# Variances of three norms as columns, their root and inverse on two columns, the inverse spread by products with the identity

### What does this kernel compute?

```python
def _rmsnorm(x, g):
    xf = x.astype(jnp.float32)
    y = xf * lax.rsqrt(jnp.mean(xf * xf, axis=-1, keepdims=True) + NORM_EPS)
    return (y * g.astype(jnp.float32)).astype(x.dtype)

def layer_norm(x, g, b):
    x32 = x.astype(jnp.float32)
    mu = jnp.mean(x32, axis=-1, keepdims=True)
    xc = x32 - mu
    var = jnp.mean(xc * xc, axis=-1, keepdims=True)
    y = xc * lax.rsqrt(var + EPS) * g.astype(jnp.float32) + b.astype(jnp.float32)
    return y.astype(x.dtype)
```

### What does the change do?

For norms 2, 4 and 6 the squares become the weights and one column of ones is streamed: 16 products of one column in place of 8 of 256, and two columns of sums (one for each half of the tokens) in place of a 128x256 tile. Root and reciprocal work on these two columns. Two products then spread them: a column, broadcast over 128 columns as weights, times the identity gives the inverse of 128 tokens in all partitions. VectorE multiplies by this from PSUM. Of the 8 unread products, 2 stand ahead of the spreading and 2 behind it. Norm 0 stays.

```diff
--- before.py
+++ after.py
@@ -204,6 +204,7 @@
         turned1 = rows1b[:, 1024:1040].rearrange("p (a k) -> p a k", a=2)
         turned2 = rows1b[:, 1040:1072].rearrange("p (a l k) -> p a l k", a=2, l=2)
         eps_col = misc[:, 63:64]
+        inv_dev = misc[:, 60:62]
 
         def K(name, parts=P):
             at, n = CONST[name]
@@ -1054,7 +1055,12 @@
             def square_sum(n, a):
                 pe.wait_ge(S("sq_ready"), 4 * plain(n) + a + 1)
                 for c in (2 * a, 2 * a + 1):
-                    last = mmul(ps[:, 2, 0:T], K("ones"), sq[:, T * c:T * c + T], start=(c == 0), stop=(c == C - 1))
+                    if n == 0:
+                        last = mmul(ps[:, 2, 0:T], K("ones"), sq[:, T * c:T * c + T], start=(c == 0), stop=(c == C - 1))
+                        continue
+                    for tt in range(TT):
+                        last = mmul(ps[:, 2, tt:tt + 1], sq[:, T * c + P * tt:T * c + P * tt + P], K("ones")[:, 0:1],
+                                    start=(c == 0 and tt == 0), stop=(c == C - 1), skip_group_check=True)
                 if a == 3:
                     last.then_inc(S("sq_mm"), 1)
 
@@ -1079,7 +1085,13 @@
                     for a in range(4):
                         square_sum(n, a)
                 if n:
-                    idle_products(7, 8)
+                    idle_products(7, 2)
+                    pe.wait_ge(S("inv_ready"), plain(n))
+                    for tt in range(TT):
+                        last = mmul(ps[:, 3, P * tt:P * tt + P], inv_dev[:, tt:tt + 1].to_broadcast([P, P]), ident,
+                                    start=True, stop=True)
+                    last.then_inc(S("inv_mm"), 1)
+                    idle_products(7, 2)
 
             def turn_pair(n, a):
 
@@ -1741,7 +1753,8 @@
             def std(n):
 
                 act.wait_ge(S("sq_mm"), plain(n) + 1)
-                func(st[:, :], ps[:, 2, 0:T], ACT.Sqrt, bias=eps_col, scale=1.0 / D).then_inc(S("std_ready"), 1)
+                dst, src = (inv_dev, ps[:, 2, 0:TT]) if n else (st[:, :], ps[:, 2, 0:T])
+                func(dst, src, ACT.Sqrt, bias=eps_col, scale=1.0 / D).then_inc(S("std_ready"), 1)
 
             def gain(n):
 
@@ -2114,8 +2127,14 @@
                 if n >= 5:
                     center(n)
                 dve.wait_ge(S("std_ready"), plain(n) + 1)
-                link(V.reciprocal(st[:, :], st[:, :]))
-                for ins in pairs(hT if n < 4 else xT, st[:, :], ALU.mult):
+                if n:
+                    V.reciprocal(inv_dev, inv_dev).then_inc(S("inv_ready"), 1)
+                    dve.wait_ge(S("inv_mm"), plain(n))
+                    by = ps[:, 3, 0:T]
+                else:
+                    link(V.reciprocal(st[:, :], st[:, :]))
+                    by = st[:, :]
+                for ins in pairs(hT if n < 4 else xT, by, ALU.mult):
                     ins.then_inc(S("xn_ready"), 1)
 
             def normalise_x(n):
```

### What does the profiler show before the change?

One profiled execution on the slowest core, in us unless ns is written; L12 is line 12 of the kernel. 1 busy time (PEld: TensorE's weight loads), 2 busy tenths in 40 slices (PEclk: granted clock), 3 DMA queues, 4 the chain that ended last, 5 costly groups with the idle time before them and its releaser, 6 DMA issues.

```text
span 2188.3 us, 31075 instructions
## 1 busy us (share of the span) xinstructions
PE 1778.1 (81%) x13285; PEld 1112.9 (51%) x13285; DVE 445.4 (20%) x1063; ACT 396.9 (18%) x907; POOL 0.6 (0%) x5
## 2 busy tenths in 40 slices
PE   7989999899999988998987565656789975756657
PEld 5868665568576655686844121211577641212214
DVE  3242211123633111225211000000234310000002
ACT  3131311122623111234211000000223210000001
POOL 0000000000000000000000000000000000000000
PEclk9999999999999999999999787787999998786878
DMA  9867899986647999843499999999933799999996
GB/s 358 276 252 266 324 394 394 383 241 229 220 147 313 364 395 396 300 135 135 173 351 420 421 421 422 421 422 421 351 136 112 280 413 421 421 421 421 421 422 273
DMA packets 185024, 716.00 MB, mean 327 GB/s; under 512 B 28428, under 2 KB 95928, under 8 KB 114360
## 3 DMA queue, kind: packets, MB, share of 16 engines
q1 hardware_dynamic: 184172, 713.48, 83.5%
q10 hardware_dynamic: 716, 0.53, 0.1%
HBM read 826.16 MB, written 1.05 MB: 378 GB/s over the span
## 4 chain that ended last, share of the span: by engine, by line
PE 57%; DMA 34%; DVE 4%; SPq 2%; ACT 1%; issue 1%; DVEq 0%; ACTq 0%
DMA ring<-in_w 27%; PE ps L1002 19%; PE ps L1429 7%; PE ps L1352 7%; DMA ring<-in_moe_w_up 5%; PE ps L1362 3%; PE ps L1470 3%; PE ps L1380 3%; PE ps L1336 2%; PE ps L979 2%; PE ps L1144 2%; SPq L823 1%; DMA ring<-in_ada_w 1%; PE ps L1071 1%; PE ps L1186 1%
## 5 line engine op out<-in xcount | busy, mean ns | idle before, releaser
L1429 PE MATMUL ps<-ring,ptb 128*32 128x512 f32 x1936 | 318.8, 809 | 204.4 <-DMA ring<-in_w 190.7
L1429 PEld LDWEIGHTS ps<-ring,ptb 128*32 128x32 f32 x1936 | 84.1, 142 | 426.3 <-issue 410.9
L1470 PE MATMUL ps<-ring,pb 128*32 128x512 f32 x1024 | 141.7, 708 | 73.8 <-DMA ring<-in_w 72.5
L1002 PE MATMUL ps<-xT,ring 128*128 128x256 f32 (+2 forms) x640 | 145.0, 385 | 1.0 <-ACT xT L1758 0.4
L1002 PEld LDWEIGHTS ps<-xT,ring 128*128 128x128 f32 (+2 forms) x640 | 116.5, 185 | 29.0 <-issue 8.6
L1470 PEld LDWEIGHTS ps<-ring,pb 128*32 128x32 f32 x1024 | 37.9, 127 | 170.3 <-issue 167.7
L2531 DVE TENSOR_TENSOR kT<-pb,ps 128x1024 f32<-128x1024 f32 x8 | 9.8, 1221 | 536.2 <-ACT pb L1948 536.2
L1002 PE MATMUL ps<-oT,ring 128*128 128x256 f32 x512 | 114.0, 381 | 2.0 <-DVE oT L2288 1.1
L1002 PE MATMUL ps<-hT,ring 128*128 128x256 f32 x480 | 106.3, 384 | 1.3 <-ACT hT L1758 1.3
L1352 PE MATMUL ps<-ring,vt 128*32 128x256 f32 x1536 | 92.6, 400 | 15.4 <-DMA ring<-in_moe_w_up 13.6
L1002 PEld LDWEIGHTS ps<-oT,ring 128*128 128x128 f32 x512 | 96.2, 190 | 15.6 <-DVE oT L2288 2.0
(11 more groups left out here) (463 smaller groups left out, 1945.4 us busy)
## 6 DMA issues: line engine op xcount, KB each, us to landing
ring<-in_w SPq DMA_DIRECT2D x370, 1024.0 KB
ring<-in_moe_w_gate SPq DMA_DIRECT2D x96, 1024.0 KB
ring<-in_moe_w_up SPq DMA_DIRECT2D x96, 1024.0 KB
ring<-in_moe_w_down SPq DMA_DIRECT2D x96, 1024.0 KB
ring<-in_ada_w SPq DMA_DIRECT2D x48, 1024.0 KB
ring<-in_diff_w_in SPq DMA_DIRECT2D x12, 1024.0 KB
ring<-in_w_o SPq DMA_DIRECT2D x8, 1024.0 KB
ring<-in_ple_gate_w SPq DMA_DIRECT2D x8, 1024.0 KB
```

The source lines that it names most:

```text
L1002: last = mmul(o, l, r, start=start, stop=stop)
L1429: last = mmul(ps[32 * j:32 * j + 32, 2 * a + h, :], xg[:, k, 32 * j:32 * j + 32], w[j][2 * k2 + h], start=(k == 0), stop=(k == C - 1))
L1470: last = mmul(ps[32 * j:32 * j + 32, 6 + h, :], hidT2[:, c, 32 * j:32 * j + 32], w[j][2 * c2 + h], start=(c == 0), stop=(c == C - 1))
```

### How long did it take before?

| | before |
|---|---|
| time, median of 3 runs | 2194.75 us (2192.29 to 2197.65) |
| the profiled execution's own time | 2190.09 us |
| its span in the trace | 2188.3 us |
| mean granted TensorE clock | 0.896 |
| PE busy | 1778.1 us, 81% |
| DVE busy | 445.4 us, 20% |
| ACT busy | 396.9 us, 18% |
| chain that ended last | PE 57%, DMA 34%, DVE 4%, ACT 1% |

### Did it help?

Change in run time: +0.19%.

The kernel after takes 2200.61 us (median of 20 executions, 2195.43 to 2204.60) against 2196.44 us of the kernel before in the same comparison. The ratio is 1.0019 with an interval of 1.001 to 1.0027, that is +4.2 us (2.2 to 5.9). Its profiled execution, the slowest of the twenty, spans 2202.8 us at a mean granted clock of 0.895.

A forecast was written before the change was run, and what follows sets the result against it. The prediction took an engine-to-engine chain to bound the kernel at the three norms. Per norm 0.8 us won met 0.8 us lost, with perhaps 0.2 us hidden at norm 6: no difference, 2194.5 us, range 2191 to 2198.5.

The forecast's parts named there:

- The chain of root, reciprocal and first multiplication: At norms 2, 4 and 6: multiplication starts about 1.6 us after the sum instead of 2.4, 0.8 us won per norm.
- The narrow sum: Sum of squares at each norm: 32 records take about 4.3 us against 3.5 for sixteen wide, 0.8 us lost per norm.
- All terms: Gains and losses over the three norms: about zero at norms 2 and 4, -0.2 us at norm 6; between -2 and +3.
- The strongest way to slower: Sum at each norm: 32 weight loads don't overlap, 0.25 us per record, sum 8 us, some 3.7 us lost per norm, 2206 us.

### Why was the prediction wrong?

The forecast was no difference, 2194.5 us with a range of 2191 to 2198.5; measured were 2200.61 us and a ratio clear of one. Of the 6.1 us between them, 1.7 are the kernel before itself, whose median was 2194.75 us of three executions when the forecast was made and 2196.44 of twenty afterwards. The main cause is TensorE's clock: sums of squares made of one-column products let it fall to half (1.2 of 2.4 GHz) at each of the three norms, and work at half speed lost 4.1 us there, against 2.75 us that the shorter chain won. At the norms this is shown; of the time at the end it explains a part, as said below. Point by point:

- **The chain of root, reciprocal and first multiplication was said to shorten by 0.8 us at each norm.** Right as long as the clock is full. On two columns the root took 0.26 us and the reciprocal 0.17 us, where 128x256 had taken 0.47 and 1.75. From the end of the sum to the first multiplication passed 1.47 us in place of 2.39 at norm 2, where the clock fell only at the end of this stretch; at norm 6, where it fell before, 2.80 us.
- **The narrow sum was said to cost 0.8 us more, 4.3 us for 32 weight loads.** This term was mis-sized: at full clock it took 3.63 us, 0.113 us for each record, as much as 8 products of 256 columns (3.62 us). The Trainium skill, "TensorE: Matmul & The Clock Gate", section "LDWEIGHTS (loading the stationary operand)", sets the time of a weight load by its columns, which gives an estimate of 0.107 us for 128; the distance of 0.113 us from one record to the next is near it, while a single load stands in the trace with 0.19 us and overlaps its neighbours. The cost that cancelled the gain in the forecast did not exist.
- **All terms were priced at full clock, and a fall of it was put at nothing.** This is the step that failed. The granted clock over the three norms was 1.00 before and 0.88, 0.88 and 0.74 after. The time at each norm, from the first record of the sum to the first evacuation of the next projection, went from 14.85, 14.49 and 11.50 us to 14.61, 14.59 and 13.01 us, 1.4 us more in all; a second trace of the same kernel showed 1.9 us more. With the same chain but 128 columns of ones behind each weight load, the clock stayed at 1.00 and these times were 13.93, 13.58 and 10.58 us, 2.75 us less than before. So the fall cost 4.1 us at the norms, more than the 2.75 us that the change won there. That the forecast missed by no more than it did is luck in part: the cost of the sum that did not exist, 0.8 us a norm, stood in for part of the cost of the clock.
- **The strongest way to slower was said to be weight loads that don't overlap.** They did overlap. The way to slower was one that no term held: work that keeps PE and PEld busy in all of 3.63 us, and yet lets the clock fall. The trace of the kernel before showed it where 28 one-column records stand behind norm 4: the clock was 1.00 through them and 0.51 in the 3.40 us behind. In the kernel before, putting 16 unread one-column products in place of 8 unread wide ones, with nothing else touched, lowered the clock at two of the three norms and made the kernel 0.25% slower (interval 0.15 to 0.35%).

The number of unread products (those whose result nobody reads, 8 before and 4 after) was not the cause: with 8 of them as before, the clock fell all the same (0.89, 0.90, 0.77), and the kernel before with only 4 wide ones kept 1.00. Nor were the two products that spread the inverse over the partitions and the multiplication that reads it from PSUM, which the kernel with 128-column sums has as well.

What stays open is the rest of the size. A loss of 1.4 to 1.9 us at the norms stands against +4.2 us (2.2 to 5.9) in the first comparison and +1.5 us (-0.9 to +4.0) in a second one of the same two kernels. A delay put in at the norms arrived at the end one for one within its interval (18.7 us became 21.1, 18.2 to 23.9), so the loss at the norms counts, but it explains only part of the first figure. One place behind norm 4, the one with the 28 one-column records, looks as if it held more: the same 325 TensorE records took 46.18 us at clock 0.96 before and, in both traces of the changed kernel, 47.85 and 47.84 us at 0.93; with 128-column sums they took 46.17 us. But with the narrow sums and 8 unread products they took 46.18 us at 0.96 as well. These are the stretches of the kernel before, of the kernel after, and of the one with narrow sums and 8 unread products:

```profile
967.01:1013.19 46.18, 45.57 (x325) 37.75 (x326) 13.49 (x34) 10.78 (x18) 0.00 (x0) 0.96 0.34 115
```

```profile
978.46:1026.31 47.85, 47.24 (x325) 39.02 (x326) 13.49 (x34) 10.77 (x18) 0.00 (x0) 0.93 0.33 110
```

```profile
977.49:1023.67 46.18, 45.57 (x325) 37.74 (x326) 13.50 (x34) 10.78 (x18) 0.00 (x0) 0.96 0.33 114
```

The change touches nothing there, and narrow sums at the norms don't always bring the longer fall; whether they make it likelier is not shown. Likewise the kernel with 128-column sums should have shown its 2.75 us at the end and showed +0.2 us (-2.2 to +2.4); the kernel with the reciprocal left out won 5.34 us at the norms and 2.4 us (0.4 to 4.4) at the end. In the comparison that timed them together, the changed kernel and the one with 128-column sums lie only 1.6 us apart (2197.77 and 2196.14), with an interval of at least 2.2 us to either side of each. So that the fall of the clock is paid at the end rests on the kernel with narrow unread products (3.2 us more at the norms, +5.5 us at the end) and on the delay, not on this pair. Where gains go behind the norms was not settled.

### What carries over to other kernels?

Price a product that streams one column not only by its time but by what it does to the clock of the work behind it: compare the granted clock of the stretch before and after, since a busy PE row doesn't show the fall. Where a narrow sum is wanted for short work on other engines, stream more columns than are needed if the weight load hides them; here the sum with 128 columns took 3.84 us in place of 4.84 at norm 6 and 3.73 in place of 3.63 at norm 2, though the whole kernel was then no faster than before the change. A few microseconds won on a chain in the middle of a long kernel may not arrive at its end, while a delay there did in full.

### What did the runs show of the hardware?

- The granted clock fell from 1.00 to about 0.5 in or just behind stretches in which TensorE was occupied without a gap by weight loads of 128x128 and one-column products (norm 6 of the changed kernel: 1.00 from the start of the sum to 1578.20 us, 0.52 from there to 1585.00; 28 such records in the kernel before: 1.00 in their 3.20 us, 0.51 in the 3.40 us behind). The Trainium skill, "TensorE: Matmul & The Clock Gate", says under "What's actually happening" that "the default state is throttled, and activity releases the throttle". The runs fit this, with an addition: the clock fell although the engine was never idle in those stretches.
- The fall isn't certain: the same narrow products behind the sum lowered the clock at norms 2 and 4 (0.90 and 0.89) and not at norm 6 (1.00).
- A reciprocal on VectorE took 1.75 us for 256 columns, 0.20 for 8 and 0.17 for 2; the multiplications that read the inverse from PSUM took 2.48 us for four, as with SBUF (2.50).
